# Own token tiles first, a joint prefix product for V and K, the residual loaded tile by tile, and a reordered end

## What was changed

- The 1040 own tokens are normed first, then the prefix; the first three x tiles are requested at once, the fourth after the first K slab. The constants are loaded in two pieces, the rotary tables later.
- For retention, one product of 512 columns per prefix token tile gives V and K side by side (`P`), from two slabs next to each other. ACT copies V with the decay factor in it, DVE rotates K in row layout; the `ktp` transposes of the retention units and their ACT copies are gone.
- The residual x (`xoT`) is loaded in 16 pieces of one feature tile, each when some more of the merge is done, not in 4 pieces.
- The first pair of feed-forward slabs is used block by block.
- The last product (w_down, part 4) has blocks of 448, 380 and 212 columns, and goes block by block from feature tile 8 on (before: from 12). ACT multiplies by the norm's weight right after the squares; the final scaling on DVE is one instruction per four feature tiles.

The diff, cut to its core:

```diff
+FBL = [(0, 448), (448, 828), (828, 1040)]
+
 TT = [(i * 128, (i + 1) * 128) for i in range(16)] + [(2048, 2064)]
+
+TX = TT[8:] + TT[:8]
...
-        s = len(self.order) % 4
+
+        s = (len(self.order) + (2 if len(self.order) < 4 else 0)) % 4
...
+    half = lambda q, b, d: (q, 0, b, d)
+    beside = {3: [half("K", 2, 0)], 4: [half("K", 2, 1)], 5: [half("Q", 2, 0)], 6: [half("Q", 2, 1)], 7: [half("K", 3, 0)],
+              8: [half("K", 3, 1), ("GD", 2)], 9: [half("Q", 3, 0), half("Q", 3, 1)], 10: [("GD", 3)],
+              11: [half("K", 4, 0), half("K", 4, 1)], 12: [("GD", 4)], 13: [half("Q", 4, 0), half("Q", 4, 1)]}
     out = [("X", 0)]
-
-    def both(q, b):
-        out.extend([(q, 0, b, 0), (q, 0, b, 1)])
...
+            out.append(("V", 0, i + 7) if i < 10 else ("P", 0, i - 10))
+        out += beside.get(i, [])
+    return out + [("P", 0, 7), ("GD", 0), ("GD", 1)]
...
-        return (gates + own + [("K", k, b, d) for b in (0, 1) for d in (0, 1)] + pre
-                + [("K", k, b, d) for b in (2, 3, 4) for d in (0, 1)] + [("Q", k, b, d) for b in (2, 3, 4) for d in (0, 1)])
+        return (gates + own + [("P", k, t) for t in range(8)] + [("K", k, b, d) for b in (2, 3, 4) for d in (0, 1)] + [("Q", k, b, d) for b in (2, 3, 4) for d in (0, 1)])
...
-        out[2 * c].append(("ktp", k, c))
+        if not UNITS[k][0]:
+            out[2 * c].append(("ktp", k, c))
...
+def last_order():
+
+    return [(nt, b) for nt in range(8) for b in range(3)] + [(nt, b) for b in range(3) for nt in range(8, 16)]
+
+
+def ffn_order(f, j):
+
+    halves = range(2 if j < 5 else 1)
+    if f == 0 and j == 0:
+        return [(q, b) for b in range(3) for q in halves]
+    return [(q, b) for q in halves for b in range(3)]
+
...
-            if f == 3 and nt == 13 and b:
+            if f == 3 and nt == 9 and b:
...
+        def values_and_keys(it):
+
+            t0, t1 = TT[it[2]]
+            if it[1] == 0:
+                normed(t0, t1)
+            slab(("V", it[1]), 4096)
+            slab(("K", it[1]), 4096)
+            wv = Hv(O_RING + st.slot[("V", it[1])] * 8192, 8192).rearrange("p (x k n) -> p x k n", x=2, k=KT)
+            assert st.slot[("K", it[1])] == st.slot[("V", it[1])] + 1
+            o = begin(it).rearrange("p (x n) -> p x n", x=2)
+            h = hx(t0, t1)
+            for kt in range(KT):
+                ins = pe.matmul(o, lhsT=h[:, kt, :], rhs=wv[:, :, kt, :], start=kt == 0, stop=kt == KT - 1)
             ins.then_inc(gemm_done, 1)
 
...
-                    ins = pe.matmul(ps[6][:, dt * 256:(dt + 1) * 256], lhsT=KTK[n % 2][:, dt * 128:(dt + 1) * 128], rhs=VSP[:, c, :],
+                    ins = pe.matmul(ps[6][:, dt * 256:(dt + 1) * 256], lhsT=KPT[:, c, dt * 128:(dt + 1) * 128] if nd == 2 else KTK[n % 2][:, 0:128], rhs=VSP[:, c, :],
...
-                    column_sums(("RF", b - 1), b - 1, 48 + acc_at[b - 1])
-        column_sums(("RF", 2), 2, 48 + acc_at[2])
+                if f == 3 and nt == 9 and b:
+                    column_sums(("RF", b - 1), b - 1, 48 + 24 + 8 * b)
+        column_sums(("RF", 2), 2, 96)
...
+            elif kind == "P":
+
+                k, t = it[1:]
+                h = UNITS[k][1]
+                o = gemm(it)[:, 0:256]
+                if k:
+                    w.wait_ge(kv_done, N_KV[("kvp", k - 1, 7)] + 1)
+                act.activation(out=VSP[:, t, :], in_=o, func=AF.Identity, scale=CST[:, C_DKP + h * 8 + t:C_DKP + h * 8 + t + 1]).then_inc(vp_ready, 1)
...
+            w.wait_ge(sq_ready, sq[0])
+            xs = X1T[:, nt, FBL[b][0]:FBL[b][1]]
+            act.activation(out=xs, in_=xs, func=AF.Copy, scale=CST[:, C_NFIN + nt:C_NFIN + nt + 1]).then_inc(xw_ready, 1)
+            if nt == 9 and b:
...
+        def rotate_rows(it):
+
+            k, t = it[1:]
+            w.wait_ge(csp_in, 16)
+            w.wait_ge(vp_ready, N_P[it] + 1)
+            w.wait_ge(rot_ready, N_ROT[it])
+            if k:
+                w.wait_ge(kv_done, N_KV[("kvp", k - 1, 7)] + 1)
+            x = gemm(it)[:, 256:512].rearrange("p (a f) -> p a f", a=2)
+            xc = ROT[0][:, 0:256].rearrange("p (a f) -> p a f", a=2)
+            xs = ROT[1][:, 0:256].rearrange("p (a f) -> p a f", a=2)
+            dve.tensor_tensor(out=xc, in0=x, in1=CSP[:, 0, t:t + 1, :].broadcast_to([128, 2, 128]), op=ALU.mult)
+            dve.tensor_tensor(out=xs, in0=x, in1=CSP[:, 1, t:t + 1, :].broadcast_to([128, 2, 128]), op=ALU.mult).then_inc(emptied[gt.bank[it]], 1)
+            emptied_of(it)
+            dve.tensor_tensor(out=KPT[:, t, 0:128], in0=xc[:, 0, :], in1=xs[:, 1, :], op=ALU.subtract)
+            dve.tensor_tensor(out=KPT[:, t, 128:256], in0=xs[:, 0, :], in1=xc[:, 1, :], op=ALU.add).then_inc(rot_ready, 1)
...
+        def final_norm(b, g):
+
+            t0, t1 = FBL[b]
+            w.wait_ge(col_rstd, 4 + b)
+            w.wait_ge(xw_ready, 24 + 8 * (b + 1))
+            xs = X1T[:, 4 * g:4 * g + 4, t0:t1]
+            dve.tensor_tensor(out=xs, in0=xs, in1=RST[b][:, 0:t1 - t0].unsqueeze(1).broadcast_to([128, 4, t1 - t0]), op=ALU.mult).then_inc(y_ready, 1)
+
+        order = last_order()
         for x, (nt, b) in enumerate(order):
-            key = ("FD", 2, nt, b)
-            w.wait_ge(emptied[gt.bank[key]], gt.use[key] + 1)
+            for b2 in range(3):
+                key = ("FD", 2, nt, b2)
+                w.wait_ge(emptied[gt.bank[key]], gt.use[key] + 1)
             add_columns(("FD", 3, nt, b), nt, b)
             if x:
-                add_squares(*order[x - 1])
-            if nt == 14 and b:
-                norm_columns(b - 1, C_NFIN, X1T, 3 + b, y_ready)
-        add_squares(*order[47])
-        norm_columns(2, C_NFIN, X1T, 6, y_ready)
+                add_squares(*order[x - 1], FBL)
+            if b == 1 and nt >= 12:
+                final_norm(0, nt - 12)
+            elif b == 2 and nt in (12, 14):
+                final_norm(1, nt // 2 - 6)
+        add_squares(*order[47], FBL)
+        final_norm(1, 2)
+        final_norm(1, 3)
+        for g in range(4):
+            final_norm(2, g)
 
 
...
-        sp.dma_start(out=CST, in_=cst).then_inc(const_in, 16)
-        for i, (t0, t1) in enumerate(TT):
+        sp.dma_start(out=CST[:, 0:C_CM], in_=cst[:, 0:C_CM]).then_inc(const_in, 16)
+        for i, (t0, t1) in enumerate(TX):
             w.wait_ge(xn_ready, i - 2)
-            if i == 1:
-                w.wait_ge(ring_in[st.slot[("V", 0)]], 16)
-            elif i in (2, 3):
-                w.wait_ge(x_in[i - 1], 16)
-            src = xp[t0:t1, :] if i < 8 else xo[t0 - T_PRE:t1 - T_PRE, :]
+            if i == 3:
+                w.wait_ge(ring_in[st.slot[("K", 0)]], 16)
+            src = xp[t0:t1, :] if t0 < T_PRE else xo[t0 - T_PRE:t1 - T_PRE, :]
             sp.dma_start(out=XT[i % 3][0:t1 - t0, :], in_=src).then_inc(x_in[i % 3], 16)
             if i == 3:
+                sp.dma_start(out=CSO, in_=cso).then_inc(cso_in, 16)
+            if i == 8:
                 sp.dma_start(out=CSP, in_=csp).then_inc(csp_in, 16)
-            if i == 9:
-                sp.dma_start(out=CSO, in_=cso).then_inc(cso_in, 16)
+        sp.dma_start(out=CST[:, C_CM:NCST], in_=cst[:, C_CM:NCST]).then_inc(mask_in, 16)
         for g in range(3):
...
-        for g in range(4):
-            if g == 3:
-                w.wait_ge(mt_ready, 48)
-            sp.dma_start(out=X1T[:, 4 * g:4 * g + 4, :], in_=xv[:, 4 * g:4 * g + 4, :]).then_inc(x1_in[g], 16)
+        for t in range(16):
+            w.wait_ge(mt_ready, 3 * FILL + 3 * t if t < 12 else 48)
+            sp.dma_start(out=X1T[:, t, :], in_=xv[:, t, :]).then_inc(x1_in[t // 4], 16)
         yv = yoT.rearrange("(k p) t -> p k t", p=128)
-        for b, (t0, t1) in enumerate(FB):
+        for b, (t0, t1) in enumerate(FBL):
             for g in range(4):
-                w.wait_ge(y_ready, 16 * b + 4 * g + 4)
+                w.wait_ge(y_ready, 4 * b + g + 1)
                 sp.dma_start(out=yv[:, 4 * g:4 * g + 4, t0:t1], in_=X1T[:, 4 * g:4 * g + 4, t0:t1]).then_inc(y_out, 16)
         w.wait_ge(y_out, 16 * 12)
...
+def _rope_rows(pos):
+
+    return np.ascontiguousarray(_rope(pos).reshape(128, 2, -1, 128).transpose(3, 1, 2, 0))
```

More of the change, by code:

```diff
@@ L200, in group_time @@
         return 1.0
-    return 2.0 if it[0] == "K" and it[2] < 2 else 347.0 / 256
+    return 2.0 if it[0] == "P" or it[0] == "K" and it[2] < 2 else 347.0 / 256
 def all_items():
@@ L209, in all_items @@
         slots = slots_of(k - 1) if k else []
-        groups = [i for i, it in enumerate(dense) if it[0] in ("V", "K", "Q", "G", "M")]
+        groups = [i for i, it in enumerate(dense) if it[0] in ("V", "P", "K", "Q", "G", "M")]
         total = sum(group_time(dense[i]) for i in groups[1:])
@@ L247, in rotations @@
             out[it[:3]] = len(out)
+        elif it[0] == "P":
+            out[it] = len(out)
     return out
@@ L262, in group @@
             st.last[s] = gt.no[key]
-    slab(("V", 0), 1); slab(("K", 0), 1); slab(("GD",), 1); slab(("Q", 0), 1)
```

(88 more changed lines are left out.)

73 lines of the change are left out of this document (29 added, 44 removed).

## The program it belongs to

```python
h = rmsnorm(x, norm_mix)
qa, ka, va, gdown, ga, qb, kb, vb, gb, mg = split(h @ w_in)      # D = 2048
# retention, per head: dk = dv = 256, fixed decay gamma, rotary on q and k
o_b, s_b = chunked_linear_attention(rotary(q), rotary(k) / 16, v, log_gamma, s0)
# GLA, per head: dk = 128, dv = 256, decay from logsigmoid(gdown @ w_gate_up + b)
o_a, s_a = chunked_linear_attention(q / sqrt(128), k, v, glog, s0)
y_a = (rmsnorm_head(o_a) * silu(ga)) @ w_a_up
y_b = (layernorm_head(o_b) * silu(gb)) @ w_b_up
x = x + (sigmoid(gate_a) * y_a + sigmoid(gate_b) * y_b) @ w_out
x = x + (silu(rmsnorm(x) @ w_gate) * (rmsnorm(x) @ w_up)) @ w_down   # 5632 wide
y = rmsnorm(x, norm_final)
```

## The kernel as it stood

| what | before |
|---|---|
| device time, median of 3 runs | 2325.69 us (2325.02 to 2326.12) |
| span of the profiled execution | 2325.4 us (cores 2311.7 to 2325.4) |
| PE busy | 2192.4 us, 94% |
| DVE, ACT busy | 789.4 us, 525.7 us |
| queue of the weight loads (casting) | 132.21 MB, 52.1% of the 16 DMA engines' span |
| queue of all other transfers | 88.56 MB, 13.1% of the 16 DMA engines' span |
| PE busy in 0 to 20 us, 20 to 60 us, 60 to 100 us | 1.86, 20.04, 33.95 us |
| last matmul of unit 0, first of unit 1 | about 160.1 us, 160.78 us |
| PE busy in 2260 to 2300 us, 2300 to 2326 us | 25.52, 1.49 us |

### One profiled run, no edit

How to read it: one execution, slowest core, us unless ns; L and a number is a source line. 1 busy time by engine, 2 the same in 40 slices (tenths; PEclk the granted TensorE clock), 3 DMA queues, 4 the chain that set the end, 5 groups by cost and what they waited for, 6 DMA issues and landing times.

```text
span 2325.4 us, 40848 instructions; the slowest of 8 cores (2311.7 to 2325.4 us)
## 1 busy us (share of the span) xinstructions
PE 2192.4 (94%) x15452; PEld 1463.5 (63%) x15452; DVE 789.4 (34%) x1762; ACT 525.7 (23%) x1214; POOL 200.9 (9%) x190
## 2 busy tenths in 40 slices
PE   3899999999999999999999899999999999999993
PEld 2666666666766766566666556666666666666661
DVE  3744545455434433322223531131113111311155
ACT  3423333335544535011112211000000000001131
POOL 0000000000000010221210000110011001100100
PEclk9999999999999999999999999999999999999996
DMA  9655646476554574978978556566657775666557
GB/s 212 182 76 135 113 119 109 124 117 148 101 84 81 106 93 67 186 64 79 82 82 119 64 55 73 63 87 78 73 59 83 83 76 56 87 86 73 53 67 147
DMA packets 393918, 223.38 MB, mean 96 GB/s; under 512 B 139872, under 2 KB 389232, under 8 KB 391408
## 3 DMA queue, kind: packets, MB, share of 16 engines
q0 software_dynamic: 328624, 132.21, 52.1%
q1 hardware_dynamic: 65104, 88.56, 13.1%
HBM read 317.69 MB, written 35.26 MB: 152 GB/s over the span
## 4 chain that ended last, share of the span: by engine, by line
PE 89%; DVE 5%; DMA 3%; issue 1%; ACT 1%; DVEq 0%; POOL 0%; SPq 0%; ACTq 0%; POOLq 0%
PE ps L549 51%; PE ps L750 18%; PE ps L572 10%; PE ps L741 5%; DVE arena L1309 2%; DMA arena<-w_bup 1%; DMA arena<-xp 1%; PE ps L679 1%; PE ps L689 1%; DMA arena<-w_in 1%; PE ps L619 0%; PE ps L560 0%; DVE arena L1044 0%; PE ps L668 0%; PE ps L637 0%
## 5 line engine op out<-in xcount | busy, mean ns | idle before, releaser
L549 PE MATMUL ps<-arena 128*128 128x346 bf16 (+2 forms) x8144 | 1258.4, 314 | 0.7 <-ACT arena L895 0.7
L549 PEld LDWEIGHTS ps<-arena 128*128 128x128 bf16 x8144 | 790.6, 98 | 424.8 <-issue 9.4
L750 PE MATMUL ps<-arena 128*128 128x346 bf16 (+1 forms) x2880 | 428.0, 312 | 5.6 <-DVE arena L1331 3.9
L750 PEld LDWEIGHTS ps<-arena 128*128 128x128 bf16 x2880 | 282.0, 98 | 152.1 <-issue 8.4
L572 PE MATMUL ps<-arena 128*128 128x256 bf16 (+1 forms) x2176 | 264.0, 276 | 0.0
L1331 DVE TENSOR_TENSOR arena<-arena,ps 128x348 bf16<-128x348 f32 x132 | 68.1, 516 | 546.3 <-PE ps L549 546.3
L1022 ACT ACTIVATE arena<-ps 128x348 f32<-128x348 f32 x132 | 60.7, 460 | 790.8 <-PE ps L549 790.8
L572 PEld LDWEIGHTS ps<-arena 128*128 128x128 bf16 (+1 forms) x2176 | 207.4, 99 | 38.8 <-issue 13.3
L1291 DVE TENSOR_TENSOR arena<-arena,ps 128x346 f32<-128x346 f32 (+1 forms) x240 | 123.9, 516 | 266.8 <-PE ps L750 266.8
L741 PE MATMUL ps<-arena 128*128 128x346 bf16 (+1 forms) x768 | 121.2, 314 | 6.8 <-DMA arena<-w_bup 5.4
L1283 DVE TENSOR_TENSOR arena<-ps,arena 128x346 f32<-128x346 f32 (+1 forms) x96 | 49.9, 520 | 211.8 <-PE ps L741 208.4
(11 more groups left out here) (110 smaller groups left out, 1274.2 us busy)
## 6 DMA issues: line engine op xcount, KB each, us to landing
arena<-w_in POOLq DMA_DIRECT2D x24, 1024.0 KB, 12.5
arena<-w_fd POOLq DMA_DIRECT2D x32, 704.0 KB, 10.2
arena<-w_in POOLq DMA_DIRECT2D x40, 512.0 KB, 10.6
arena<-w_fg POOLq DMA_DIRECT2D x20, 1024.0 KB, 12.9
arena<-w_fu POOLq DMA_DIRECT2D x20, 1024.0 KB, 16.6
arena<-sr SPq DMA_DIRECT2D x64, 256.0 KB, 3.0
rs<-arena SPq DMA_DIRECT2D x64, 256.0 KB, 3.2
arena<-xoT SPq DMA_DIRECT2D x4, 2080.0 KB, 19.8
```

The lines of the kernel that those rows point to most:

```text
L549: ins = pe.matmul(o, lhsT=wv[:, kt, c0:c0 + m], rhs=h[:, kt, :], start=kt == 0, stop=kt == KT - 1)
L750: ins = pe.matmul(o, lhsT=wv[:, kt, (nt % 2) * 128:(nt % 2) * 128 + 128], rhs=MT[:, kt, t0:t1], start=kt == 0, stop=kt == nk - 1)
```

## Expected

TensorE was taken to bound the kernel wherever it isn't starved (94% busy); gains of 18 (start), 13 (retention's prefix), 5 (residual) and 7 us (end) sum to 43 us, giving 2283 us, between 2266 and 2301.

## Timing with the edit

New time over old: 1.0089, so slower.

The changed kernel is slower: 2349.64 us (median) against 2326.51 us, a ratio of 1.0089 (95% interval 1.0076 to 1.0103). 2283 us had been forecast. Executions in which one die ran at a lower clock and longer than the other are not counted in comparisons, here one of six each (2725.64 and 2647.77 us), and the medians of the five that count are 2348.46 and 2326.12 us.

A forecast was written before the change was run, and what follows sets the result against it.

The forecast's parts named there:

- Retention's prefix: Prefix products of the retention units: 32.1 us become 28.9 us per unit, 3 us less, 12 to 13 us over four units.
- with short waits for the copies on top: Retention units' prefix: short waits for the copies come on top of the summed matmul times; no size given.
- The rival: Joint product with three banks waits for ACT and DVE at every tile; 60 us over units 1 to 3, 2342 us; slower: 0.03.
- Start: Norm and unit 0: V, K and three x tiles there at about 30 us, unit 0 ends near 142, gain 18 us.
- some 108 us of PE work follow: Unit 0: after slabs and tiles land at about 30 us, TensorE works some 108 us, so it ends near 142.
- Residual: Loads of residual x: in small pieces they no longer hold up w_bup, whose one wait of 5.4 us goes.
- End: Last output: DMA engines full, so the end moves as much as the first block is ready earlier, about 7 us.

## Afterwards

### Why the prediction was wrong

**The main cause.** 2283 us had been forecast, 43 us less; measured were 2348.46 us against 2326.12 us. The changed kernel is slower because in units 1 to 3 VectorE rotates K by rows, inside the chain that frees a PSUM bank for TensorE. Each rotation waits for a joint product of 3.6 us, and the scaling of a head's output stands behind it; so TensorE waits up to 2.3 us at a time, 12 times and 20.3 us in these units on core 0 (before, 6 times and 5.2 us), and runs the next product partly at half clock, 5.3 us instead of 3.6. With nothing changed but the place of the rotation in VectorE's order, units 2 and 3 fell from 119.7 and 119.2 us to 107.8 us, and where no core fell to a clock of 0.81 such kernels (with one more transfer, or with two small gate products moved as well) took 2295 to 2304 us against 2324.1 us before.

**The part of the lower clock.** In most executions of the first measurement a pair of cores ran at a clock of 0.81 from about 161 to 322 us, and these took 12 to 16 us more than the one execution that counts and had none (2336.23 us). It isn't needed for the outcome: measured again, eight of ten executions had none, and took 2331 to 2338 us against 2324.0 us before. What brings it is open. A step from weak to full products, a transfer and the joint products in units 1 to 3 were the guesses; no run separates them from the chip, as kernels with and without it ran on different chips or differed in too few executions.

**Retention's prefix: forecast 3 us less a unit.** The change of matmuls was summed from their mean times, 32.1 us before and 28.9 us after. With the rotation later a unit takes 107.8 us, 3.8 us less than the 111.6 before; but PE's busy time fell only by 1.3 us (108.7 to 107.4), and the rest is idle time that the kernel before had, so the near hit is partly luck. The step that failed is what stood beside that sum, "with short waits for the copies on top": the waits that go with ACT's key copies were thought of, and the rotation's new place in DVE's queue was put at nothing. In the kernel before, a prefix product of V had no work on DVE at all, and 8 of 12 prefix products were of that kind; only the four 512-column products of K had, and next to them the waits of 1.4 us could already be seen. The change turned all of the prefix into products of that kind. Result: on the six cores without 0.81 a median of 27 us more over units 1 to 3 and not 10 less, so 37 of the 67 us between the forecast and the result. As an estimate from the stage times, the 0.81 clock is some 20 of the others and the start 14, less 5 us by which the residual and the end did better than forecast.

**The rival.** The forecast's strongest way to a slower kernel had the joint products wait for their three PSUM banks, for ACT and DVE "in turn at every tile", 2.5 us 24 times, and 2342 us. The time was near by luck, the place wasn't: PE has no wait at a joint product. It was the small steps between the products that waited, for another result of VectorE.

**Start: forecast 18 us, got 4.** The median core ended unit 0 at 160 us, after 163. The forecast had two slabs and three x tiles landed at 30 us, and unit 0 at its end at 142 us (30 + 108 is 138; the other 4 us are not explained). The step that failed is that after 30 us "some 108 us of PE work follow" without a wait. The fourth x tile was ready late, and the third slab (Q) was issued only at 37.4 us, after GpSimd had waited for that x tile, and took 30.4 us to land beside x tiles and 2 MB of rotary tables, against the 9.6 us of the estimate; PE waited 11.6 us for it. The DMA engines were at a share of 0.96 in the first 55 us (0.93 before, on its slowest core). An engine-time per transfer, worked out from a queue's share, did not tell here when it lands. The chain of waits of the changed kernel (start, us, what) has that slab as its longest piece:

```profile
37.39 30.44 DMA arena<-w_in
...
67.96 4.80 PE ps L554 x16
```

**Residual: forecast 5 us, got 8.** The merge took 283.9 us on all cores, after 288 to 295 us. Besides the wait for w_bup of 2.5 to 8.4 us, which the forecast took from one core alone, the half clock behind it went (mean clock 0.92 to 0.97 at 925 to 990 us before; after, the merge runs at 1.00).

**End: forecast 7 us, got about 9.** From the last product's last matmul to the end it is 19 to 25 us, after 27 to 34, and the products end 1.2 us sooner. The direction was right, the reason not quite: the DMA engines were taken to be full at the end. Before, they moved 164 and 205 GB/s at shares of 1.12 and 1.13 in the two windows from 2300 to 2320 us; but 10 us of the new end moved 329 GB/s at a share of 0.87. What lets them is not shown. After the last output's issue 7 us are left, not 13; the narrower last block of 212 columns, scaled in four instructions, would explain it, but no run has it alone. The outputs and the last scaling in the timeline of the changed kernel (start, us, instruction):

```profile
2308.85 31.00 SPq L1525 DMA_DIRECT2D yoT<-arena  x12
...
2331.12 7.20 DVE L1397 TENSOR_TENSOR arena<-arena 128x1520 f32<-128x1520 f32 x6
```

Its window from 2310 to 2320 us (length, busy us of PE, PEld, DVE, ACT, POOL, granted clock, DMA share, GB/s):

```profile
2310.00:2320.00 10.00, 4.66 (x33) 3.26 (x32) 8.78 (x11) 4.47 (x9) 0.00 (x0) 0.80 0.87 329
```

### What to carry to other kernels

When work moves from one engine to another, follow the receiving engine's program order around the new work: an instruction that has to wait for a long product blocks whatever stands behind it, and what stands behind it may be the one result that frees a bank. Place work that waits for a new product behind short work on older results; here that one move of four instructions was worth 12 us a unit. Add the half clock to the price of a wait: here 2.3 us of waiting cost 4.0 us, as the product behind it took 5.3 us and not 3.6.

### What the runs showed of the hardware that wasn't expected

- Beside 1.2 and 2.4 GHz the granted clock has a level of 0.81. By the mean clocks it came to pairs of cores (0 and 1, 2 and 3, 4 and 5, or 6 and 7), mostly to one of them; in one execution of the changed kernel to three, cores 0 to 3 at 0.967 to 0.970 and 6 and 7 at 0.969 and 0.972. On the four cores whose trace shows it, it sets in at 161 to 163 us and ends at 321 to 323 us, while PE goes on with the same kind of products. A 346-column group of 16 takes 3.01 us in it and 2.51 us without. The Trainium skill, page "TensorE: Matmul & The Clock Gate", section "Part 1: The HAM clock gate (the "warmup" mystery)", knows a clock of 13/16 from a limit on peak current, and has it take a whole die and hold while the load lasts. The level agrees (13/16 is 0.8125). The two executions traced with it differ: it took two of a die's four cores and ended under load, and in most executions of the kernel before no pair's mean clock shows it. The page's picture does fit other executions, as one of the kernel before with all of cores 0 to 3 at a mean clock of 0.81 to 0.82 over 2736.63 us.
- How often such a pair came differed: five of six executions of the changed kernel in its first measurement, whose chip isn't on record, and two of ten when it was measured again; four of five with the rotation later and, on the same chip, none of five with the joint product in unit 0 alone. With so few executions neither the chip nor the kernel is shown to be the cause.
- A 512-column product whose moving operand comes as two pieces of 256 columns from two slabs runs as fast as one in a single piece: 3.62 us for 16 matmuls, as for the K products of the kernel before.
